# The MLP of a hybrid decoder step taken by groups of four token tiles: 512 moving columns in the up projection

## The chip, the cores and the metric

The kernel runs on the 8 cores of one Trainium2 chip, the same program on each, every core with its own part of the batch. A core has five engines with queues of their own: TensorE (PE, matrix products; PEld is its weight load), VectorE (DVE), ScalarE (ACT), GpSimd (POOL) and SyncE (SP, which here only issues transfers). Engines meet through semaphores alone. The metric is the device time of the slowest core in microseconds (us), the median of several executions. Lower is better.

## The reference

One layer of a decoder step: a retention branch and a state-space branch, merged by gates into `merged`, and then an MLP. All of it is modulated by a vector `c`. What the change touches is the last part, for 17 tiles of 128 tokens per core (16 prompt tiles of one sequence, and one tile of 16 short decode sequences), with D = 1024 and a hidden width of 4096, and beside it the retention state that the decode sequences return:

```python
    x = x + gt1 * jnp.einsum('bld,de->ble', merged, w_out)
    h2 = rms_norm(x, norm2_g) * (1 + sc2) + sh2
    ff = jnp.einsum('blf,fd->bld', jnp.square(jax.nn.relu(jnp.einsum('bld,df->blf', h2, w_up))), w_down)
    x = x + gt2 * ff
    ...
    y_prompt = rms_norm(yp, norm_f_g)
    y_sample = rms_norm(ys, norm_f_g)
```

## The kernel before

The program is written engine by engine; what stands in one engine's function is executed in that order, and each instruction waits for the semaphore counts written ahead of it. Three stages follow each other: stage 1 goes over the 17 tiles (projections, retention, state space), stage 2 goes over them again (gates, output projection, second norm), stage 3 is the MLP. Stage 2 leaves for every tile T the transposed, normed activations h2 (bf16, 256 KB) in the DRAM tensor `h2d` and the residual x1 (f32, 512 KB) in `x1d`, since the on-chip arena is full.

Stage 3 before, per tile T:

- **SP** loads `h2d[T]` into one of two buffers `hT2` (L2448), and `x1d[T]` into one of three buffers `x13` (L2458). `load_h2(T)` waits until the up projection of tile T-2 is done (`f_up`), and stands three tiles ahead of the store of the result in SP's order.
- **PE** runs `up_F(T)`: 8 blocks of 4 chunks of the hidden width. A chunk is 8 matmuls (over D) with 128 columns of `w_up` as weights and the tile's 128 tokens as moving columns (L1061), so 256 matmuls per tile. The blocks go round four PSUM banks, 2 to 5.
- **ACT** takes the ReLU of a block out of PSUM (L1390), **DVE** squares it (L1928) into one of two hidden buffers `hid2`.
- **PE** runs `down_F(T)`: 64 matmuls with 128 hidden units x 128 tokens as weights and 512 columns of `w_down` as moving data (L1075), into banks 6 and 7. The first two tiles are done together in `down_F01` (L1091), by quarters of `w_down` as these land.
- **The end of a tile, `end_F(T)`**: DVE multiplies by the gate gt2 (L1955, counts `f_ga`) and adds x1 (L1958), ACT sums the squares (L1398), DVE and POOL work out the norm's factor (L1962, L2210), DVE scales into the buffer `yo` (L1968, counts `f_yo`), SP stores it to `yout` (L2497).

PE's order is up(T+1), then down(T): while the end of tile T-1 runs on the other engines, PE has the next up projection in front of it.

The weights `w_up` and `w_down` are loaded and cast by transfers that POOL issues during stage 2 and at its end; the four quarters of `w_down` go into places of weights that stage 2 still reads, so they are issued last (L538). Beside the MLP the decode sequences' states are updated, one small step on PE (`state_dec`, 4 matmuls, L1105), with `Vm_F` and `Rn_F` on DVE, a load of the old state and a store of the new one on SP (L2465, L2469).

Of the kernel before, what the change touches and what calls it, by code (L numbers as in the profile page):

```python
# [110 lines left out]
def build_program(cd):  # L111
# [53 lines left out]
    with es:  # L165
# [181 lines left out]
        hid0 = AR.alloc([32, 128], BF16)  # L347
        rl2 = [AR.alloc([512], BF16) for _ in range(2)]
        Rn2 = [AR.alloc([4, 128], F32)]
# [4 lines left out]
        yo = AR.alloc([D], F32)  # L354
        AR.at(SPEC)
        x13 = [x2[0], x2[1], AR.alloc([D], F32)]
        gt2P = AR.alloc([D], F32)
        hid1 = AR.alloc([32, 128], BF16)
        gt2D = AR.alloc([D], F32)
        gfb = AR.alloc([D], F32)  # L360
        hbB = AR.alloc([D], BF16)
        junkB = AR.alloc([D], F32)
        Vm = [AR.alloc([512], BF16) for _ in range(2)]
        hid2 = [hid0, hid1]
        AR.at(S5W + 24 * KB)
        Rn2.append(AR.alloc([4, 128], F32))

# [136 lines left out]
        d_h2 = [sem("d_h2%d" % i) for i in range(2)]  # L504
        d_x1 = [sem("d_x1%d" % i) for i in range(3)]
# [5 lines left out]
        f_dh = sem("f_dh")  # L511
# [55 lines left out]
        def up_block(T, pos):  # L567

            return (pos + 4) % 8 if T == 2 else pos

        def seqs_of(T):

            return {3: (0, 1), 4: (2, 3), 5: (4, 5)}.get(T, (T,) if 6 <= T <= 15 else ())
# [5 lines left out]
        def pe_program(e):  # L579
# [465 lines left out]
            def up_F(T, lo=0, hi=8):  # L1045
                e.wait_ge(d_h2[T % 2], 16 * (T // 2 + 1))
                for pos in range(lo, hi):
                    f4 = up_block(T, pos)
                    i = 8 * T + pos
# [8 lines left out]
                    for fi in range(4):  # L1058
                        f = f4 * 4 + fi
# [4 lines left out]
            F_ORDER = list(range(16, 32)) + list(range(16))  # L1064

            def down_F(T):
                if T == NT - 1:
                    e.wait_ge(g_Rn, 16)
                else:
                    e.wait_ge(f_ga, T)  # L1070
                e.wait_ge(f_hid, 8 * T + 8)
                b = 0 if T == NT - 1 else 6
                for hf in range(2):
                    for i, f in enumerate(F_ORDER):
                        ins = e.matmul(bank(b + hf), lhsT=hid2[T % 2][:, f, :], rhs=wdn(f)[:, hf * 512:(hf + 1) * 512], start=i == 0, stop=i == 31)  # L1075

                    if hf == 1 or T == NT - 1:
                        ins.then_inc(f_dn, 1)

            def down_F01(chunks):  # L1080

                e.wait_ge(p_ba, NT)
                e.wait_ge(n_hT, 2 * NT)
                e.wait_ge(f_hid, 16)
                for c in chunks:
                    e.wait_ge(d_wdn[c], 32 if c < 3 else 48)
                    for T in range(2):
                        for hf in range(2):
                            for i in range(c * 8, c * 8 + 8):
                                f = F_ORDER[i]  # L1090
                                ins = e.matmul(bank((6 if T == 0 else 0) + hf), lhsT=hid2[T][:, f, :], rhs=wdn(f)[:, hf * 512:(hf + 1) * 512], start=i == 0, stop=i == 31)  # L1091
                        if c == 3:
                            ins.then_inc(f_dn, 1)
                        if c == 1 and T == 0:
                            ins.then_inc(f_dh, 1)

            def state_dec(b_):

                e.wait_ge(g_Vm, b_ + 1)
                if b_ >= 2:  # L1100
                    e.wait_ge(g_Rn, b_ - 1)
                else:
                    e.wait_ge(f_ga, 2)
                for h in range(4):
                    ins = e.matmul(bank(b_ % 2)[:, h * 128:(h + 1) * 128], lhsT=krd[:, h, :], rhs=Vm[b_ % 2][:, h * 128:(h + 1) * 128], start=True, stop=True)  # L1105
                ins.then_inc(g_kv, 1)

            up_F(0)
            front_2(16, 1)
            up_F(1)  # L1110
            down_F01((0, 1))
            up_F(2, 0, 4)
            down_F01((2, 3))
            up_F(2, 4, 8)
            for T in range(2, NT):
                if T + 1 < NT:
                    up_F(T + 1)
                for b_ in seqs_of(T):
                    state_dec(b_)
                down_F(T)  # L1120

        def act_program(e):
# [259 lines left out]
            def up_F(T, lo=0, hi=8):  # L1382
                for pos in range(lo, hi):
                    i = 8 * T + pos
# [7 lines left out]
            def end_F(T):  # L1392
# [3 lines left out]
                else:  # L1396
                    e.wait_ge(p_mrg, 2 * NT)
                e.activation(out=hbB, in_=junkB, func=AF.Square, accum_out=stat[:, 24:25]).then_inc(n_sq, 1)  # L1398

            up_F(0)  # L1400
            front2_hT(16, 1)
            up_F(1)
            up_F(2, 0, 4)
            end_F(0)
            up_F(2, 4, 8)
            end_F(1)
            for T in range(2, NT):
                if T + 1 < NT:
                    up_F(T + 1)
                    end_F(T)  # L1410
            T = NT - 1
            for hf in range(2):
# [4 lines left out]
                e.activation(out=hbB[:, c], in_=junkB[:, c], func=AF.Square, accum_out=stat[:, 24 + 3 * hf:25 + 3 * hf]).then_inc(n_sq, 1)  # L1417

        def dve_program(e):
# [495 lines left out]
            def up_F(T, lo=0, hi=8):  # L1915
                for pos in range(lo, hi):
                    f4 = up_block(T, pos)
                    i = 8 * T + pos
                    e.wait_ge(f_rl, i + 1)
                    if T == 1 and pos == 0:  # L1920
                        e.wait_ge(n_sq, 2 * NT)
                    if T == 2 and pos == 0:
                        e.wait_ge(f_dh, 1)
                    if T == 2 and pos == 4:
                        e.wait_ge(f_dn, 1)
                    if T >= 3 and pos == 0:
                        e.wait_ge(f_dn, T - 1)
                    e.tensor_tensor(out=hid2[T % 2][:, f4 * 4:(f4 + 1) * 4, :].rearrange("p a b -> p (a b)"), in0=rl2[i % 2], in1=rl2[i % 2], op=MUL).then_inc(f_hid, 1)  # L1928
# [9 lines left out]
            def Rn_F(b_):  # L1938
# [5 lines left out]
                for h in range(4):  # L1944
                    ins = e.scalar_tensor_tensor(out=Rn2[s2][:, h, :], in0=R0f[s2][:, h, :], scalar=float(cd[1][h]), in1=bank(s2)[:, h * 128:(h + 1) * 128], op0=MUL, op1=ADD)
                ins.then_inc(g_Rn, 1)

            def end_F(T):
                e.wait_ge(f_dn, T + 1)
                e.wait_ge(d_gt2, 160)  # L1950
                if T >= 1:
                    e.wait_ge(f_yo, T)
                    e.wait_ge(n_sq, 2 * NT + T)
                b = 0 if T == 1 else 6
                e.tensor_tensor(out=junkB, in0=PS[:, 512 * b:512 * (b + 2)], in1=gt2D if T == PD else gt2P, op=MUL).then_inc(f_ga, 1)  # L1955
                e.wait_ge(f_ga, T + 1)
                e.wait_ge(d_x1[T % 3], 16 * (T // 3 + 1))
                e.tensor_tensor(out=junkB, in0=junkB, in1=x13[T % 3], op=ADD).then_inc(f_x2, 1)  # L1958
# [5 lines left out]
                if T >= 1:  # L1964
                    e.wait_ge(d_y, 16 * T)
                else:
                    e.wait_ge(s_Q, 16)
                e.scalar_tensor_tensor(out=yo, in0=junkB, scalar=stat[:, 26:27], in1=gfb, op0=MUL, op1=MUL).then_inc(f_yo, 1)  # L1968

            up_F(0)  # L1970
            up_F(1)
            up_F(2, 0, 4)
            end_F(0)
            up_F(2, 4, 8)
            end_F(1)
            for T in range(2, NT):
                for b_ in seqs_of(T):
                    Vm_F(b_)
                if T + 1 < NT:
                    up_F(T + 1)  # L1980
                for b_ in seqs_of(T):
                    Rn_F(b_)
                if T < NT - 1:
                    end_F(T)
# [3 lines left out]
            e.wait_ge(n_sq, 2 * NT + T)  # L1988
            for hf in range(2):
                c = slice(hf * 512, hf * 512 + 512)  # L1990
                e.wait_ge(f_dn, T + 1 + hf)
                e.tensor_tensor(out=junkB[:, c], in0=bank(hf), in1=gt2P[:, c], op=MUL).then_inc(f_ga, 1)
                e.wait_ge(f_ga, T + 1 + hf)
                if hf == 0:
                    e.wait_ge(d_x1[T % 3], 16 * (T // 3 + 1))
                e.tensor_tensor(out=junkB[:, c], in0=junkB[:, c], in1=x13[T % 3][:, c], op=ADD).then_inc(f_x2, 1)
# [6 lines left out]
            e.wait_ge(d_y, 16 * T)  # L2003
            for hf in range(2):
                c = slice(hf * 512, hf * 512 + 512)
                e.scalar_tensor_tensor(out=yo[:, c], in0=junkB[:, c], scalar=stat[:, 26:27], in1=gfb[:, c], op0=MUL, op1=MUL).then_inc(f_yo, 1)
# [205 lines left out]
        def sp_program(e):  # L2212
# [228 lines left out]
            def load_h2(T):  # L2441
                if T < 2:
                    e.wait_ge(p_gs, 2 * (15 + 2 * T))
                    e.wait_ge(d_h2s, 16 * 2)
# [169 lines left out]
```

## Time and profile before

| what | value |
|---|---|
| device time, median of 3 executions | 1178.94 us (1178.92 to 1179.91) |
| span of the profiled execution, slowest core (core 2) | 1177.4 us |
| spans of the eight cores | 1161.9 to 1177.4 us |
| PE busy | 1024.4 us, 87% of the span |
| DVE, ACT, POOL busy | 46%, 34%, 22% of the span |
| stage 3 on PE, first up projection to the last down matmul | 678.8 to 1169.4 us |

The profiled execution's span lies 1.5 us under the median of the executions timed without a profile. Matmuls are pipelined: the duration printed for one is not its price, the distance between the starts of two is. Times within the span are counted from its start.

### The profile page before, as it was taken

Reading aid. Unit: us, or ns where it says so; the run is one execution under the profiler, and the core shown is the slowest. Engines: PE = TensorE matmul, PEld = TensorE weight load, DVE = VectorE, ACT = ScalarE, POOL = GpSimd, SP = SyncE. Lnnn points to the kernel's source line nnn. Section 1 sums busy time; section 2 is a strip of 40 time slices with the busy share of each in tenths; the row PEclk is TensorE's granted clock in tenths of the full one; section 3 lists DMA queues with packets and bytes.
Section 4 is the critical chain, followed back from the end, with each engine's and each line's share of the span. In section 5 each row is a group of like instructions: output and inputs, shape, how many; then the busy total and the mean of one; then the engine's idle time right before and its main releaser. Section 6 shows DMA issues by size and latency. Waiting matters only on the chain.

```text
span 1177.4 us, 31682 instructions; the slowest of 8 cores (1161.9 to 1177.4 us)
## 1 busy us (share of the span) xinstructions
PE 1024.4 (87%) x12315; PEld 758.8 (64%) x12388; DVE 536.6 (46%) x1032; ACT 399.5 (34%) x880; POOL 258.3 (22%) x266
## 2 busy tenths in 40 slices
PE   0448879777688689999999997999999999999997
PEld 0325446555454668888888795677777777777773
DVE  3523776757568647674544420233332222322222
ACT  1215377754454324443344351122212212111110
POOL 1724334533434224241222210000000000000000
PEclk9979899887899989999999999999999999999998
DMA  9985378962873945434985599312221221222100
GB/s 174 170 151 117 81 147 156 203 123 54 172 125 82 201 110 157 145 102 125 214 189 154 149 209 219 86 52 92 86 94 66 64 65 64 71 68 73 53 29 36
DMA packets 115922, 139.21 MB, mean 118 GB/s; under 512 B 53032, under 2 KB 74152, under 8 KB 115776
## 3 DMA queue, kind: packets, MB, share of 16 engines
q0 software_dynamic: 26608, 45.62, 24.6%
q1 hardware_dynamic: 84272, 84.88, 24.5%
q10 hardware_dynamic: 4896, 6.69, 1.6%
q8 instruction: 101, 1.65, 0.6%
q14 instruction: 45, 0.37, 0.1%
HBM read 144.23 MB, written 38.54 MB: 155 GB/s over the span
## 4 chain that ended last, share of the span: by engine, by line
PE 65%; DMA 11%; DVE 9%; POOL 6%; issue 5%; another core or an unknown queue 1%; ACT 1%; DVEq 0%; SPq 0%; POOLq 0%; ACTq 0%
PE PS L1061 18%; PE PS L1075 17%; PE PS L954 5%; PE PS L932 5%; PE PS L914 5%; DMA arena<-w_down 4%; POOL arena L2024 3%; PE PS L999 2%; PE PS L980 2%; DMA arena<-ysd 2%; DMA ysd<-arena 2%; DMA arena<-xin 2%; DVE arena L1431 2%; PE PS L641 2%; PE PS L621 2%
## 5 line engine op out<-in xcount | busy, mean ns | idle before, releaser
L1061 PEld LDWEIGHTS PS<-arena 128*128 128x128 bf16 x4352 | 244.3, 98 | 3.5
L1061 PE MATMUL PS<-arena 128*128 128x128 bf16 x4352 | 245.8, 219 | 0.0
L1075 PE MATMUL PS<-arena 128*128 128x512 bf16 x931 | 205.7, 379 | 1.5
L1075 PEld LDWEIGHTS PS<-arena 128*128 128x128 bf16 x960 | 93.3, 98 | 110.0
L1390 ACT ACTIVATE arena<-PS 128x512 bf16<-128x512 f32 x136 | 77.7, 594 | 125.7 <-PE PS L1061 85.7
L1147 ACT ACTIVATE arena<-PS,arena 128x128 bf16<-128x128 bf16 x256 | 92.9, 476 | 69.5 <-PE PS L595 54.5
L2210 POOL TENSOR_TENSOR arena<-arena 128x1 f32<-128x1 f32 x17 | 9.3, 549 | 476.9 <-DVE arena L1962 465.2
L1928 DVE TENSOR_TENSOR arena<-arena 128x512 bf16<-128x512 bf16 x136 | 56.3, 423 | 113.2 <-ACT arena L1390 112.3
L1955 DVE TENSOR_TENSOR arena<-PS,arena 128x1024 f32<-128x1024 f32 x16 | 19.6, 1224 | 187.4 <-PE PS L1075 171.2
L1398 ACT ACTIVATE arena<-arena 128x1024 bf16<-128x1024 f32 x16 | 16.9, 1057 | 252.9 <-DVE arena L1958 252.9
L641 PE MATMUL PS<-arena 128*128 128x512 bf16 x266 | 64.2, 397 | 17.3 <-ACT arena L1258 17.0
L621 PE MATMUL PS<-arena 128*128 128x512 bf16 x255 | 68.5, 429 | 7.8 <-DVE arena L1755 2.9
L954 PE MATMUL PS<-arena 128*128 128x512 bf16 x267 | 61.7, 385 | 3.0 <-DVE arena L1859 2.8
L914 PE MATMUL PS<-arena 128*128 128x128 bf16 x1088 | 63.6, 219 | 0.0
L932 PE MATMUL PS<-arena 128*128 128x128 bf16 x1088 | 63.5, 219 | 0.0
L932 PEld LDWEIGHTS PS<-arena 128*128 128x128 bf16 x1088 | 61.5, 98 | 0.2
L914 PEld LDWEIGHTS PS<-arena 128*128 128x128 bf16 x1088 | 61.3, 98 | 0.3
L2166 POOL TENSOR_TENSOR arena<-arena 128x1024 f32<-128x1024 f32 x17 | 39.9, 2347 | 95.4 <-DVE arena L1844 95.4
L641 PEld LDWEIGHTS PS<-arena 128*128 128x128 bf16 x272 | 26.8, 102 | 51.5 <-issue 25.2
L621 PEld LDWEIGHTS PS<-arena 128*128 128x128 bf16 x272 | 29.2, 110 | 42.8 <-issue 21.5
L595 PE MATMUL PS<-arena 128*128 128x128 bf16 x272 | 23.7, 237 | 38.0 <-DVE arena L1595 38.0
L954 PEld LDWEIGHTS PS<-arena 128*128 128x128 bf16 x272 | 26.7, 99 | 34.9 <-issue 4.9
(200 smaller groups left out, 1504.6 us busy)
## 6 DMA issues: line engine op xcount, KB each, us to landing
arena<-xin SPq DMA_DIRECT2D x34, 512.0 KB, 7.7
x1d<-arena SPq DMA_DIRECT2D x17, 512.0 KB, 4.7
arena<-x1d SPq DMA_DIRECT2D x17, 512.0 KB, 4.3
arena<-w_in POOLq DMA_DIRECT2D x4, 2048.0 KB, 29.3
arena<-w_ada POOLq DMA_DIRECT2D x8, 1024.0 KB, 13.8
arena<-w_up POOLq DMA_DIRECT2D x8, 1024.0 KB, 13.4
arena<-w_down POOLq DMA_DIRECT2D x4, 2048.0 KB, 44.3
yout<-arena SPq DMA_DIRECT2D x16, 512.0 KB, 2.9
```

Source lines behind the costliest of these rows:

```text
L621: ins = e.matmul(bank(j), lhsT=hT[:, k, :], rhs=wQK[:, k, j * 512:(j + 1) * 512], start=k == 0, stop=k == 7)
L641: ins = e.matmul(bank(2 + j), lhsT=hT[:, k, :], rhs=wVG[:, k, j * 512:(j + 1) * 512], start=k == 0, stop=k == 7)
L914: ins = e.matmul(bank(hh)[:, mi * 128:(mi + 1) * 128], lhsT=wG[:, k, m * 128:(m + 1) * 128], rhs=hT[:, k, :], start=k == 0, stop=k == 7)
L932: ins = e.matmul(bank(2 + hh)[:, mi * 128:(mi + 1) * 128], lhsT=wG[:, k, 1024 + m * 128:1024 + (m + 1) * 128], rhs=hT[:, k, :], start=k == ...
L954: ins = e.matmul(bank(6 + hf), lhsT=mrg2[T % 2][:, k, :], rhs=wout[:, k, hf * 512:(hf + 1) * 512], start=k == 0, stop=k == 7)
L1061: ins = e.matmul(bank(2 + i % 4)[:, fi * 128:(fi + 1) * 128], lhsT=wup[k][:, f * 128:(f + 1) * 128], rhs=hT2[T % 2][:, k, :], start=k == 0 ...
L1075: ins = e.matmul(bank(b + hf), lhsT=hid2[T % 2][:, f, :], rhs=wdn(f)[:, hf * 512:(hf + 1) * 512], start=i == 0, stop=i == 31)
L1147: ins = e.activation(out=dst[:, k, :], in_=bankbf(b)[:, k * 128:(k + 1) * 128], func=AF.Identity, scale=scale_[:, k, 0:1], bias=shift_[:, ...
L1390: e.activation(out=rl2[i % 2], in_=bank(2 + i % 4), func=AF.Relu).then_inc(f_rl, 1)
L1928: e.tensor_tensor(out=hid2[T % 2][:, f4 * 4:(f4 + 1) * 4, :].rearrange("p a b -> p (a b)"), in0=rl2[i % 2], in1=rl2[i % 2], op=MUL).then_i ...
L2024: done(e.tensor_tensor(out=o, in0=a, in1=b, op=op))
L2166: e.tensor_tensor(out=x2[n % 2], in0=battn, in1=x2[n % 2], op=ADD).then_inc(p_x1, 1)
```

## The change

The 17 tiles are taken as four groups of four and one of one (`GROUPS`). The activations h2 of a whole group are loaded into one buffer `hTq` (8 KB a partition, one copy of it), and the up projection runs with the four tiles' 512 tokens as moving columns: 32 blocks a group of 8 matmuls each, one PSUM bank a block. The squared hidden activations of four tiles stay on chip in 32 pieces `hidc` that lie in buffers which stage 2 has left. Then the down projection goes tile by tile, with its PSUM banks alternating between 6, 7 and 0, 1. The 17th tile keeps the old form. The state steps of the decode sequences go one before each down projection, in banks 4 and 5. To make room, x1 has one buffer (`x1q`) in place of three, gt2 has one for the prompt's and the decode tile's rows in turn, and the product, the norm's scratch and the result share one (`junkB`).

```diff
+        GROUPS = [(0, 1, 2, 3), (4, 5, 6, 7), (8, 9, 10, 11), (12, 13, 14, 15), (16,)]
...
-            def up_F(T, lo=0, hi=8):
-                e.wait_ge(d_h2[T % 2], 16 * (T // 2 + 1))
+            def up_F(g, lo, hi):
+                quad = len(GROUPS[g]) == 4
+                e.wait_ge(d_h2, 16 * (GROUPS[g][-1] + 1))
...
+                    if quad:
                         for k in range(8):
-                            ins = e.matmul(bank(2 + i % 4)[:, fi * 128:(fi + 1) * 128], lhsT=wup[k][:, f * 128:(f + 1) * 128], rhs=hT2[T % 2][:, k, :], start=k == 0, stop=k == 7)
+                            ins = e.matmul(bank(2 + i % 4), lhsT=wup[k][:, pos * 128:(pos + 1) * 128], rhs=hTq[:, :, k, :], start=k == 0, stop=k == 7)
...
-            up_F(0)
+            up_F(0, 0, 8)
             front_2(16, 1)
-            up_F(1)
-            down_F01((0, 1))
-            up_F(2, 0, 4)
-            down_F01((2, 3))
-            up_F(2, 4, 8)
-            for T in range(2, NT):
-                if T + 1 < NT:
-                    up_F(T + 1)
-                for b_ in seqs_of(T):
-                    state_dec(b_)
-                down_F(T)
+            up_F(0, 8, 32)
+            for g in range(5):
+                if g >= 1:
+                    up_F(g, 0, up_banks(g))
+                for j, T in enumerate(GROUPS[g]):
+                    if T < 16:
+                        state_dec(T)
+                    down_F(g, j)
...
+                e.wait_ge(f_rl, 32 * (b_ // 4 + 1))
                 for h in range(4):
-                    ins = e.matmul(bank(b_ % 2)[:, h * 128:(h + 1) * 128], lhsT=krd[:, h, :], rhs=Vm[b_ % 2][:, h * 128:(h + 1) * 128], start=True, stop=True)
+                    ins = e.matmul(bank(4 + b_ % 2)[:, h * 128:(h + 1) * 128], lhsT=krd[:, h, :], rhs=Vm[b_ % 2][:, h * 128:(h + 1) * 128], start=True, stop=True)
...
+            def load_h2(g):
+                if g == 0:
+                    e.wait_ge(p_bs, 2 * 13)
                 else:
-                    e.wait_ge(f_up, 8 * (T - 1))
-                    e.wait_ge(d_h2s, 16 * (T + 1))
-                e.dma_start(out=hT2[T % 2].rearrange("p a b -> p (a b)"), in_=h2d[T]).then_inc(d_h2[T % 2], 16)
+                    e.wait_ge(f_up, 32 * g)
+                e.wait_ge(d_h2s, 16 * (GROUPS[g][-1] + 1))
+                for j, T in enumerate(GROUPS[g]):
+                    e.dma_start(out=hTq[:, j].rearrange("p a b -> p (a b)"), in_=h2d[T]).then_inc(d_h2, 16)
...
+            for g in range(5):
+                if g >= 1:
+                    load_h2(g)
+                for T in GROUPS[g]:
+                    if T < NT - 1:
+                        store_Rn(T)
+                        if T + 2 < 16:
+                            load_R0f(T + 2)
+                        e.wait_ge(f_yo, T + 1)
+                        e.dma_start(out=yout[T], in_=junkB).then_inc(d_y, 16)
+                        load_x1(T + 1)
...
+                    if T == PD - 1:
+                        load_gt(1, 1, gt2P, d_gt2)
+                    if T == PD:
+                        load_gt(1, 0, gt2P, d_gt2)
```

`load_x1(T)` now waits for `f_yo` of the tile before (the one buffer); in `down_F` the first tile waits for all four quarters of `w_down` at once; PD = 8 is the decode tile, T = 16 the last prompt tile.

**SP where a tile of the loop ends, before.** One tile's stretch of SP's queue in stage 3 (tile 3; L2497 is the store of the result, L2458 the load of x1, L2448 the load of h2, L2469 and L2465 the state's store and load):

```order
L2448 DMA arena<-h2d 128x1024 [waits f_up,d_h2s]
L2469 DMA o_rets<-arena 128x512 [waits g_Rn]
L2465 DMA arena<-sret 128x512 [waits g_Rn]
L2469 DMA o_rets<-arena 128x512 [waits g_Rn]
L2465 DMA arena<-sret 128x512 [waits g_Rn]
L2497 DMA yout<-arena 128x1024 [waits f_yo]
L2458 DMA arena<-x1d 128x1024 [waits f_x2]
```

**SP where the first group ends, in the changed program.** Tile 3's part, then the load of the second group, then tile 4 (L2465 and L2461 are the state's store and load, L2486 the result's store, L2454 the load of x1, L2446 that of h2):

```order
L2465 DMA o_rets<-arena 128x512 [waits g_Rn]
L2461 DMA arena<-sret 128x512 [waits g_Rn]
L2486 DMA yout<-arena 128x1024 [waits f_yo]
L2454 DMA arena<-x1d 128x1024 [waits f_yo]
L2446 DMA arena<-h2d 128x1024 [waits f_up,d_h2s]
L2446 DMA arena<-h2d 128x1024 x3
L2465 DMA o_rets<-arena 128x512 [waits g_Rn]
```

The load of h2 has moved: it stood ahead of tile T's result for tile T+3, and stands now behind the store of the result of the group's last tile and behind the x1 load, all four tiles of it in a row.

**PE about tiles 2 and 3, before.** The end of up(2), down(2) and the start of up(3) (L1061 is up, L1075 down):

```order
L1061 MATMUL PS<-arena 128x128 [waits f_rl]
L1061 MATMUL PS<-arena 128x128 x31
L1075 MATMUL PS<-arena 128x512 [waits f_ga,f_hid]
L1075 MATMUL PS<-arena 128x512 x63
L1061 MATMUL PS<-arena 128x128 [waits d_h20,f_rl]
L1061 MATMUL PS<-arena 128x128 x31
```

**PE where the first group ends, in the changed program.** Tiles 2 and 3 of the first group, then the up projection of the second (L1113 is the state's step, L1101 down, L1078 up with 512 columns; `d_h2q` counts the landed loads of h2):

```order
L1113 MATMUL PS<-arena 128x128 [waits g_Vm,g_Rn,f_rl]
L1113 MATMUL PS<-arena 128x128 x3
L1101 MATMUL PS<-arena 128x512 [waits f_ga]
L1101 MATMUL PS<-arena 128x512 x63
L1078 MATMUL PS<-arena 128x512 [waits d_h2q,f_rl,g_Rn]
L1078 MATMUL PS<-arena 128x512 x7
```

Before, an up projection with its own load stood between any two down projections; now four down projections stand in a row, and the up projection behind them waits for all four loads of its group.

## Rows read from the trace of the kernel before

**Rows 1.** Page, the chain that ended last, share of the span by engine.

```profile
PE 65%; DMA 11%; DVE 9%; POOL 6%; issue 5%; another core or an unknown queue 1%; ACT 1%; DVEq 0%; SPq 0%; POOLq 0%; ACTq 0%
```

**Rows 2.** Timeline of PE, stage 3: start, us, instructions, idle before and its releaser.

```profile
678.81 14.46 PE L1061 MATMUL PS<-arena 128*128 128x128 bf16 x256
693.55 14.46 PE L1061 MATMUL PS<-arena 128*128 128x128 bf16 x256
709.75 13.76 PE L1091 MATMUL PS<-arena 128*128 128x512 bf16 x62 [1.75 <-DVE arena L1928]
...
734.85 8.38 PE L1091 MATMUL PS<-arena 128*128 128x512 bf16 x31 [4.19 <-DMA arena<-w_down]
744.30 7.07 PE L1091 MATMUL PS<-arena 128*128 128x512 bf16 x31 [1.07 <-DMA arena<-w_down]
...
843.57 14.46 PE L1061 MATMUL PS<-arena 128*128 128x128 bf16 x256
...
914.74 0.39 PE L1105 MATMUL PS<-arena 128*128 128x128 bf16 x4
915.18 13.76 PE L1075 MATMUL PS<-arena 128*128 128x512 bf16 x62
928.78 14.46 PE L1061 MATMUL PS<-arena 128*128 128x128 bf16 x256
943.07 0.39 PE L1105 MATMUL PS<-arena 128*128 128x128 bf16 x4
...
1141.82 27.57 PE L1075 MATMUL PS<-arena 128*128 128x512 bf16 x125
```

**Rows 3.** Chain in order of time, one piece of stage 2 (start, us, what).

```profile
426.39 1.79 PE PS L999 x32
```

**Rows 4.** Timeline of DVE and SP, end of tile 0, then of tile 3.

```profile
748.09 1.23 DVE L1955 TENSOR_TENSOR arena<-PS,arena 128x1024 f32<-128x1024 f32 x1 [16.16 <-PE PS L1091]
...
753.17 1.28 DVE L1968 SCALAR_TENSOR_TENSOR arena<-arena 128x1024 f32<-128x1024 f32 x1 [0.90 <-POOL arena L2210]
754.54 0.34 SPq L2497 DMA_DIRECT2D yout<-arena  x1
754.98 0.37 SPq L2458 DMA_DIRECT2D arena<-x1d  x1
...
844.04 1.23 DVE L1955 TENSOR_TENSOR arena<-PS,arena 128x1024 f32<-128x1024 f32 x1 [11.72 <-PE PS L1075]
```

**Rows 5.** DMA issues, 753 to 763 us: count, KB, us from issue to landing.

```profile
yout<-arena SPq DMA_DIRECT2D x1, 512.0 KB, 2.9
arena<-x1d SPq DMA_DIRECT2D x1, 512.0 KB, 4.0
arena<-h2d SPq DMA_DIRECT2D x1, 256.0 KB, 2.7
```

**Rows 6.** Windows: engines' busy us, granted clock, DMA share, GB/s.

```profile
670.00:671.00 1.00, 1.00 (x22) 1.00 (x20) 0.79 (x2) 0.58 (x2) 0.00 (x0) 1.00 0.96 385
756.00:757.00 1.00, 1.00 (x22) 1.00 (x19) 0.22 (x1) 0.12 (x1) 0.00 (x0) 1.00 1.16 324
```

**Rows 7.** Timeline of SP: transfers issued in a row (start, us).

```profile
860.16 0.34 SPq L2469 DMA_DIRECT2D o_rets<-arena  x1
861.62 0.38 SPq L2465 DMA_DIRECT2D arena<-sret  x1
...
715.43 4.48 SPq L2348 DMA_DIRECT2D arena<-gtd  x8
```

**Rows 8.** Windows about the wait for w_down, core 2 and then core 0.

```profile
732.00:738.00 6.00, 3.15 (x8) 1.35 (x10) 0.00 (x0) 0.00 (x0) 0.00 (x0) 0.72 1.13 223
732.00:738.00 6.00, 5.60 (x15) 2.04 (x16) 0.00 (x0) 0.00 (x0) 0.00 (x0) 0.54 1.08 195
```

**Rows 9.** SP's DMA queue from 675 to 744.3 us: packets, MB, share of 16 engines.

```profile
q1 hardware_dynamic: 1984, 5.24, 24.8%
```

**Rows 10.** Timeline of ACT, the last ReLU of tile 1.

```profile
708.16 0.60 ACT L1390 ACTIVATE arena<-PS 128x512 bf16<-128x512 f32 x1 [1.19 <-PE PS L1061]
```

More of the change, by code:

```diff
@@ L346, in build_program @@
         AR.at(WK)
-        hid0 = AR.alloc([32, 128], BF16)
+        hTq = AR.alloc([4, 8, 128], BF16)
         rl2 = [AR.alloc([512], BF16) for _ in range(2)]
-        Rn2 = [AR.alloc([4, 128], F32)]
+        Vm = [AR.alloc([512], BF16) for _ in range(2)]
         assert AR.off <= S5W
@@ L503, in build_program @@
         d_wdn = [d_wQK, d_wVG, d_wU, d_wG]
-        d_h2 = [sem("d_h2%d" % i) for i in range(2)]
-        d_x1 = [sem("d_x1%d" % i) for i in range(3)]
+        d_h2 = sem("d_h2q")
+        d_x1 = sem("d_x1q")
         d_gt2 = sem("d_gt2")
@@ L1064, in pe_program @@
[L1064 to L1068, printed above, removed]
-                else:
-                    e.wait_ge(f_ga, T)
-                e.wait_ge(f_hid, 8 * T + 8)
-                b = 0 if T == NT - 1 else 6
+                            ins = e.matmul(bank(2 + i % 4), lhsT=wup[k][:, pos * 128:(pos + 1) * 128], rhs=hTq[:, :, k, :], start=k == 0, stop=k == 7)
+                    else:
+                        for fi in range(4):
+                            f = pos * 4 + fi
+                            for k in range(8):
+                                ins = e.matmul(bank(2 + i % 4)[:, fi * 128:(fi + 1) * 128], lhsT=wup[k][:, f * 128:(f + 1) * 128], rhs=hTq[:, 0, k, :], start=k == 0, stop=k == 7)
@@ L1073, in down_F @@
+                    ins.then_inc(f_up, 1)
+            def down_F(g, j):
+                T = GROUPS[g][j]
+                if T == 0:
+                    e.wait_ge(p_ba, NT)
+                    for c in range(4):
+                        e.wait_ge(d_wdn[c], 32 if c < 3 else 48)
+                elif T == 1:
+                    e.wait_ge(n_hT, 2 * NT)
+                else:
+                    e.wait_ge(f_ga, T - 1)
+                b = down_bank(T)
                 for hf in range(2):
-                    for i, f in enumerate(F_ORDER):
-                        ins = e.matmul(bank(b + hf), lhsT=hid2[T % 2][:, f, :], rhs=wdn(f)[:, hf * 512:(hf + 1) * 512], start=i == 0, stop=i == 31)
+                    for f in range(32):
+                        if j == 0 and hf == 0 and f % 8 == 0:
+                            e.wait_ge(f_hid, 32 * g + (f + 8) * up_banks(g) // 32)
+                        ins = e.matmul(bank(b + hf), lhsT=hid_of(g, j, f), rhs=wdn(f)[:, hf * 512:(hf + 1) * 512], start=f == 0, stop=f == 31)
@@ L1077, in down_F @@
                     if hf == 1 or T == NT - 1:
                         ins.then_inc(f_dn, 1)
[L1080 to L1095, printed above, removed]
@@ L1379, in act_program, with up_F @@
             sq_2(16)
[L1382 removed]
+            def up_F(g, lo, hi):
                 for pos in range(lo, hi):
[L1384 removed]
+                    i = 32 * g + pos
                     e.wait_ge(f_up, i + 1)
@@ L1963, in end_F @@
                 e.wait_ge(n_rs, 2 * NT + T + 1)
[L1964 to L1984, printed above, removed]
+                e.scalar_tensor_tensor(out=junkB, in0=x1q, scalar=stat[:, 26:27], in1=gfb, op0=MUL, op1=MUL).then_inc(f_yo, 1)
+            up_F(0, 0, 24)
+            Vm_F(0)
+            up_F(0, 24, 32)
+            for g in range(5):
+                if 1 <= g <= 3:
+                    up_F(g, 0, 24)
+                    Vm_F(4 * g)
+                    up_F(g, 24, 32)
+                if g == 4:
+                    up_F(g, 0, 8)
+                for T in GROUPS[g]:
+                    if T < NT - 1:
+                        Rn_F(T)
+                        if T % 4 < 3:
+                            Vm_F(T + 1)
+                        end_F(T)
             T = NT - 1
             e.wait_ge(f_yo, T)
-            e.wait_ge(n_sq, 2 * NT + T)
+            e.wait_ge(d_y, 16 * T)
             for hf in range(2):
```

170 lines of the change are left out of this document (74 added, 96 removed).

## Prediction

> **What bounds the kernel now.** The chain that ended last comes first: PE holds 65% of it [rows 1], so the question for stage 3 is what PE does and what it waits for. The timeline of PE answers it [rows 2]: from 744.30 us on one product follows the other and no row carries a wait. A down projection of a tile takes 915.18 to 928.78, that is 13.60 us; an up projection 928.78 to 943.07, 14.29 us; a state step 914.74 to 915.18, 0.44 us. Divided by their counts, a matmul with 512 columns costs 13.60 / 64 = 212.5 ns, one with 128 columns 14.29 / 256 = 55.8 ns, so four narrow ones cost 223.3 ns. Only the start of the stage has waits: 1.75 us for DVE, 4.19 and 1.07 us for quarters of `w_down`. Behind the last matmul lies an end that the change leaves alone: it starts 27.2 us after 1141.82, at 1169.0, and 8.4 us later the span is over.
>
> **The wide up projection.** Of the 17 tiles 16 go wide: four groups of 256 matmuls at 212.5 ns, 4 x 54.4 = 217.6 us, in place of 16 x 14.29 = 228.6 us. Gain 11.0 us. The trace of before has no matmul whose moving columns come in four separate pieces of 128. The nearest row is L999, whose 128 columns come in eight pieces of 16: 1.79 us for 32, 55.9 ns each [rows 3], no slower than the plain ones. So nothing is added; the other bound is that nothing is gained, 11.0 us more.
>
> One rule would make this term far larger. The Trainium skill, TensorE: Matmul & The Clock Gate, section Back-to-back issue gap, gives a sustained stream of weight load and matmul about 81 ns a matmul at 128 columns and 131 ns at 512. By these figures the sum would hold an estimated gain of 16 x 256 x 81 - 4 x 256 x 131 ns = 198 us here. The trace does not agree: the same kernel's streams run at 55.8 and 212.5 ns [rows 2].
>
> **The start.** Up(0) starts at 678.81 as before: its loads stand in the same place of SP's order, four in a row instead of two, and the two more are 0.5 MB, 1.5 us at the 350 GB/s used below. No row of PE shows a wait for them before, so I take this as hidden; the bound is 1.5 us, and it would then come off the wait for `w_down`. PE then does 54.4 us of up projection and the 0.45 us of transposes that lie between 678.81 + 14.29 and 693.55 [rows 2], and reaches 733.7. The first state step now waits for the ReLU of the last block (`f_rl`), because it uses that block's bank. The price is read at the end of up(1): its last slot ends at 693.55 + 14.29 = 707.84, ACT's ReLU runs 708.16 to 708.76 [rows 10], and PE took 0.46 us from a releaser's end to its own start at 709.75; so 709.2, a wait of 1.4 us. With the state step PE asks for `w_down` at 735.5. All four quarters are wanted at once, and before, the last one let PE go at 744.30. What is competing for the DMA engines shrinks: SP's queue moved 5.24 MB in that time at 24.8% of the engines, 17.2 us, or 3.3 us a MB [rows 9]. Of this fall away two of three x1 loads, two h2 loads and the decode rows of gt2, 2.0 MB: 6.6 us, if the time goes to `w_down`. I take 737.7 for the first down matmul; the bounds are 735.5 (no wait) and 744.3 (no relief).
>
> **The ends of groups.** This is the term that decides. The loads of the next group's h2 stand behind the result's store of the group's last tile in SP's order, and that store waits for `f_yo`, the end of the tile's end. Call t0 the moment when PE could start the next product. DVE starts its first step 0.47 us later (844.04 against 843.57), and from that step to the issue of the store it is 6.45 us (748.09 to 754.54), with ACT, DVE and POOL free of other work as they will be here [rows 4]. So the store goes out at t0 + 6.92, the x1 load 0.44 later, and then the four h2 loads at 0.49 us each (three further issues took 860.16 to 861.62 [rows 7]): 7.85 to 9.3. Before, all this lay beside the next up projection; now that cover is gone, since the next up projection is what waits for the loads, and ACT and DVE have nothing in front of them either.
>
> When do they land? The least is 2.7 us behind the last issue, as one alone took [rows 5]: t0 + 12.0. But 2 MB stand in the queue. The store and the x1 load, 1.05 MB, were landed 0.44 + 4.0 = 4.44 us after the first issue [rows 5]; the h2 loads are 1.05 MB more, at 324 to 385 GB/s in the busy microseconds [rows 6], middle 350: 3.0 us. Sum t0 + 6.92 + 7.44 = 14.4. I take that, being nearest to these very transfers; the worst is the 195 to 223 GB/s of the time beside `w_down` [rows 8], say 200, t0 + 16.6.
>
> Between groups two and three SP also issues the eight pieces of gt2 for the decode tile, 0.56 us each [rows 7], 4.5 us, ahead of the h2 loads: last issue 13.8, landed 16.5 (by bytes, 2.6 MB, 15.9). Worst, at 200 GB/s, 19.2. Ahead of the 17th tile only one h2 load follows: 6.92 + 4.44 + 0.75 = 12.1, least 10.6. In all 14.4 + 16.5 + 14.4 + 12.1 = 57.4 us; the least, 12.0 + 15.9 + 12.0 + 10.6 = 50.5, the worst 16.6 + 19.2 + 16.6 + 12.7 = 65.1.
>
> After such a wait PE starts at half clock. When it waited for `w_down`, the granted clock fell to 0.5 (1.2 GHz) and came back to 2.4 GHz under work; the same number of matmuls took core 2 8.38 us behind the wait and 7.07 at 744.30 [rows 2], 1.3 lost. Core 0 worked 5.60 of 6 us at a mean clock of 0.54, core 2's mean in that stretch was 0.72 [rows 8]; at half speed 5.6 us lose 2.8. I take the middle, 2.1 each, 8.4 for four (5.2 to 11.2; a slower clock can't give time back).
>
> **What costs nothing.** The one x1 buffer: its load goes out at t0 + 7.36 and lands at 11.4, while the next tile's end needs it at 13.60 + 0.44 + 0.47 + 1.23 = 15.7; cover is the down projection of 13.60 us, and were it late, PE would still not wait, as its banks alternate. The same holds for the shared result buffer (store landed at 9.8) and for gt2's reload behind the decode tile. DVE's squares and ACT's ReLUs per block stay the same in number and lie beside 1.7 us of matmuls each.
>
> **The sum.** From the first down matmul at 737.7: 17 down projections 231.2; up projections of three groups 163.2 and of the 17th tile 14.3; 15 state steps 6.6; the `f_rl` wait of three more groups 4.2; ends of groups 57.4; half clock 8.4. Together 485.3: PE's last slot ends at 1223.0, plus 8.4 gives a span of 1231.4. The median lay 1.5 us above the profiled span: **1233 us**, 4.6% slower. The same sum for before, from 744.30 to 1169.0, is 424.7.
>
> **The rivals.**
> - *The group's loads lie under the last down projection.* Were the h2 loads out before t0, 57.4 + 8.4 us would go and the time be 1167, faster by 1%. The sign turns where the four ends cost less than 11.8 us together, 3 us each. For it: the queue is idle most of that time. Against it: SP's order, and one buffer that the loads must not touch earlier than the up projection's end. 2%.
> - *A wide matmul costs hardly more than a narrow one*, because what paces the stream is the weight load and not the columns. At the narrow pace of 55.8 ns the 1024 wide ones would take 57.1 us and not 217.6, and the time be 1072. For it: a saving in the number of weight loads is all that the change makes on PE. Against it: the down projection, with 512 columns and a new weight each time, goes at 212.5 ns [rows 2]. 1%. The section Back-to-back issue gap of the Trainium skill's TensorE: Matmul & The Clock Gate leads that way with its 131 ns.
> - *The waits are shorter than taken*, each 2.7 us behind its last issue or less, and the clock is back soon: 50.5 + 5.2 and `w_down` at 735.5 give 1221; below 1215 only with a shorter end of tile too. Slower all the same, 6% for below 1215.
> - *Eight cores in step*: all of them load at the same moment and get half the rate of [rows 6], and `w_down` gets no relief: 65.1 + 11.2 and 744.3, 1250; above 1253 if the wide stream gains nothing too, 1261. 8%.
> - *The wide stream gains nothing* because of its four pieces: 1244. Inside the range.
> - *The grouping does nothing either way*: gains and waits cancel within 0.2%. 1%.
>
> **Numbers.** 81% for a time between 1215 and 1253, which takes in the bounds above; 6% below it and slower, 8% above it. A change of less than 0.2% (2.4 us) could hardly be told from none by timing this kernel. Faster 4% (the first two rivals and 1% for what I do not see), same 1%, slower 95%.
>
> **What would show it.** In the profile after: four PE waits of 12 to 17 us ahead of an up projection, released by the loads of h2, the second the longest; half clock behind each; up projections of a group in 54.4 us; SP's loads of h2 issued 7 to 8 us after the last down matmul; a wait for `w_down` of some 2 us. The prediction is wrong if the loads of h2 leave before the result's store, or if PE shows waits inside a group.

## The result and the profile after

The changed kernel takes 1238.8 us (median of 4, 1235.92 to 1239.76) against 1178.93 us for the kernel before on the same chips: a ratio of 1.0503, 95% interval [1.0482, 1.0524]. It is 5.0% slower; 1233 us had been forecast, with 1215 to 1253 as the range. The profiled execution has a span of 1238.2 us on its slowest core (core 3), 60.8 us more than the kernel before.

The timeline of PE in stage 3 of the changed kernel shows where the time goes (L1078 is the wide up projection, L1113 the state step, L1101 down, L1083 the up projection of the 17th tile; start, us, and in brackets the idle time before with its releaser):

```profile
675.88 13.98 PE L1078 MATMUL PS<-arena 128*128 128x512 bf16 x64
690.14 41.60 PE L1078 MATMUL PS<-arena 128*128 128x512 bf16 x192
732.63 0.38 PE L1113 MATMUL PS<-arena 128*128 128x128 bf16 x4 [0.89 <-ACT arena L1395]
735.80 15.66 PE L1101 MATMUL PS<-arena 128*128 128x512 bf16 x64 [2.78 <-DMA arena<-w_down]
751.30 0.39 PE L1113 MATMUL PS<-arena 128*128 128x128 bf16 x4
751.52 13.98 PE L1101 MATMUL PS<-arena 128*128 128x512 bf16 x64
765.33 0.39 PE L1113 MATMUL PS<-arena 128*128 128x128 bf16 x4
...
779.59 13.98 PE L1101 MATMUL PS<-arena 128*128 128x512 bf16 x64
808.83 58.28 PE L1078 MATMUL PS<-arena 128*128 128x512 bf16 x256 [15.26 <-DMA arena<-h2d]
...
941.92 58.30 PE L1078 MATMUL PS<-arena 128*128 128x512 bf16 x256 [17.60 <-DMA arena<-h2d]
...
1072.66 57.79 PE L1078 MATMUL PS<-arena 128*128 128x512 bf16 x256 [15.23 <-DMA arena<-h2d]
...
1200.40 16.05 PE L1083 MATMUL PS<-arena 128*128 128x128 bf16 x256 [12.58 <-DMA arena<-h2d]
1216.29 13.98 PE L1101 MATMUL PS<-arena 128*128 128x512 bf16 x64
```

Where [rows 2] carry no wait from 744.30 us on, four stand here, 60.7 us together, each at the end of a group and each released by a load of h2. The other cores show nearly the same: the three long ones sum to 47.5 to 49.1 us, the fourth is 12.4 to 12.7. That this is also the growth of the span is chance: the slow clock behind the waits adds some 10 us, the wide up projections take 7.7 off, and smaller terms make up the rest. Inside the groups the only waits are 0.89 us for ACT ahead of a group's first state step and, in the first group, 2.78 us for `w_down`, and the forecast had both: the single x1 and result buffers cost PE nothing. And the up projections behind the waits are slow: 57.8 to 58.3 us on this core, where one without a wait takes 55.42 (the run with early loads, below).

What fills the first of the four waits is told by DVE and SP of the changed kernel. A matmul's slot runs from its start to the start of the next, and a down projection of 64 slots takes 765.33 - 751.52 = 13.81 us (the 13.98 printed runs on to the end of the last record). So the last slot of tile 3's down projection ends at 779.59 + 13.81 = 793.40:

```profile
793.88 1.23 DVE L1957 TENSOR_TENSOR arena<-PS,arena 128x1024 f32<-128x1024 f32 x1 [6.85 <-PE PS L1101]
...
799.00 1.28 DVE L1966 SCALAR_TENSOR_TENSOR arena<-arena 128x1024 f32<-128x1024 f32 x1 [0.87 <-POOL arena L2208]
800.36 0.34 SPq L2486 DMA_DIRECT2D yout<-arena  x1
800.79 0.38 SPq L2454 DMA_DIRECT2D arena<-x1d  x1
801.33 2.13 SPq L2446 DMA_DIRECT2D arena<-h2d  x4
```

The same steps as in [rows 4], 6.48 us from DVE's start to the store's issue, but then they lay beside the next up projection. The store goes out 6.96 us after the end of the slot, the loads of h2 from 7.93 on, and PE goes on at 808.83, 15.4 us after it. The DMA issues from 800 to 809 us of the changed kernel (count, KB, us from issue to landing) answer to [rows 5]:

```profile
arena<-h2d SPq DMA_DIRECT2D x4, 256.0 KB, 4.9
yout<-arena SPq DMA_DIRECT2D x1, 512.0 KB, 3.0
arena<-x1d SPq DMA_DIRECT2D x1, 512.0 KB, 4.3
```

The wait and what comes behind it, by windows (length, busy us of PE, PEld, DVE, ACT, POOL, then the granted clock, DMA share, GB/s):

```profile
794.00:808.80 14.80, 0.00 (x0) 0.00 (x1) 3.77 (x4) 1.15 (x2) 0.55 (x1) 0.62 0.42 142
808.80:814.00 5.20, 5.17 (x13) 1.85 (x14) 0.43 (x1) 0.60 (x1) 0.00 (x0) 0.50 0.00 0
814.00:868.00 54.00, 53.11 (x245) 23.80 (x244) 13.06 (x32) 18.51 (x31) 0.00 (x0) 0.99 0.00 1
```

While PE is idle the granted clock falls to half; the first 5.2 us of work then go at 0.50 (1.2 GHz), and the rest of the group's up projection at 0.99 (2.4 GHz but for its first moment).

### The profile page after: what moved, and what is told of

It reads as the page before. It is cut to its first block, busy times and chain, and to the rows that moved or that the text cites. A ratio compares the mean times of both kernels' runs of the same rounds, so it can differ in the third digit from the quotient of the medians.

```text
span 1238.2 us, 25564 instructions; the slowest of 8 cores (1225.5 to 1238.2 us)
## 1 busy us (share of the span) xinstructions
PE 1038.0 (84%) x9316; PEld 634.5 (51%) x9316; DVE 541.0 (44%) x1032; ACT 404.5 (33%) x880; POOL 257.7 (21%) x266
## 4 chain that ended last, share of the span: by engine, by line
PE 68%; DVE 9%; DMA 7%; POOL 5%; issue 5%; ACT 2%; another core or an unknown queue 1%; SPq 1%; DVEq 1%; POOLq 0%; ACTq 0%
PE PS L1101 19%; PE PS L1078 19%; PE PS L970 5%; PE PS L948 5%; PE PS L930 4%; POOL arena L2022 2%; PE PS L1015 2%; PE PS L996 2%; DMA ysd<-arena 2%; PE PS L637 2%; DMA arena<-xin 2%; DVE arena L1432 2%; PE PS L657 2%; DMA arena<-h2d 2%; DMA retd<-arena 1%
## 5 line engine op out<-in xcount | busy, mean ns | idle before, releaser
L1078 PE MATMUL PS<-arena 128*128 128x512 bf16 x1024 | 229.9, 388 | 48.1 <-DMA arena<-h2d 48.1
L1101 PE MATMUL PS<-arena 128*128 128x512 bf16 x1088 | 239.3, 381 | 2.8 <-DMA arena<-w_down 2.8
L1078 PEld LDWEIGHTS PS<-arena 128*128 128x128 bf16 x1024 | 101.7, 100 | 175.4 <-issue 60.5
L1101 PEld LDWEIGHTS PS<-arena 128*128 128x128 bf16 x1088 | 106.1, 98 | 128.7 <-issue 5.4
L1928 DVE TENSOR_TENSOR arena<-arena 128x512 bf16<-128x512 bf16 x136 | 57.8, 425 | 220.2 <-ACT arena L1395 220.1
L1395 ACT ACTIVATE arena<-PS 128x512 bf16<-128x512 f32 x136 | 81.0, 597 | 205.1 <-PE PS L1078 182.6
L637 PE MATMUL PS<-arena 128*128 128x512 bf16 x272 | 75.3, 439 | 11.8 <-ACT arena L1228 7.1
L657 PE MATMUL PS<-arena 128*128 128x512 bf16 x272 | 65.9, 398 | 13.4 <-ACT arena L1263 13.4
L970 PE MATMUL PS<-arena 128*128 128x512 bf16 x272 | 63.9, 390 | 2.6 <-DVE arena L1860 2.6
L930 PE MATMUL PS<-arena 128*128 128x128 bf16 x1088 | 63.6, 219 | 0.0
L948 PE MATMUL PS<-arena 128*128 128x128 bf16 x1088 | 63.5, 219 | 0.0
L948 PEld LDWEIGHTS PS<-arena 128*128 128x128 bf16 x1088 | 61.5, 98 | 0.2
L930 PEld LDWEIGHTS PS<-arena 128*128 128x128 bf16 x1088 | 61.3, 98 | 0.3
L637 PEld LDWEIGHTS PS<-arena 128*128 128x128 bf16 x272 | 29.4, 111 | 51.2 <-issue 31.0
L611 PE MATMUL PS<-arena 128*128 128x128 bf16 x272 | 24.0, 240 | 36.6 <-DVE arena L1596 36.4
L657 PEld LDWEIGHTS PS<-arena 128*128 128x128 bf16 x272 | 26.8, 102 | 48.0 <-issue 21.5
L1432 DVE TENSOR_TENSOR arena<-arena 128x16 f32<-128x16 f32 (+5 forms) x61 | 42.7, 700 | 10.7 <-ACT arena L1130 2.7
## 6 DMA issues: line engine op xcount, KB each, us to landing
arena<-w_up POOLq DMA_DIRECT2D x8, 1024.0 KB, 12.1
```

What stands on the lines that cost most here:

```text
L637: ins = e.matmul(bank(j), lhsT=hT[:, k, :], rhs=wQK[:, k, j * 512:(j + 1) * 512], start=k == 0, stop=k == 7)
L657: ins = e.matmul(bank(2 + j), lhsT=hT[:, k, :], rhs=wVG[:, k, j * 512:(j + 1) * 512], start=k == 0, stop=k == 7)
L930: ins = e.matmul(bank(hh)[:, mi * 128:(mi + 1) * 128], lhsT=wG[:, k, m * 128:(m + 1) * 128], rhs=hT[:, k, :], start=k == 0, stop=k == 7)
L948: ins = e.matmul(bank(2 + hh)[:, mi * 128:(mi + 1) * 128], lhsT=wG[:, k, 1024 + m * 128:1024 + (m + 1) * 128], rhs=hT[:, k, :], start=k == ...
L970: ins = e.matmul(bank(6 + hf), lhsT=mrg2[T % 2][:, k, :], rhs=wout[:, k, hf * 512:(hf + 1) * 512], start=k == 0, stop=k == 7)
L1078: ins = e.matmul(bank(2 + i % 4), lhsT=wup[k][:, pos * 128:(pos + 1) * 128], rhs=hTq[:, :, k, :], start=k == 0, stop=k == 7)
```

## The experiments

The theory on trial: the loads of the next group's h2 stand behind the last tile's end in SP's order, nothing covers them there, and PE pays the end of the tile, the transfers in the queue and a slow restart. The first rival: these loads are slow or collide with other transfers wherever they stand.

**Loads issued early.** In the changed kernel's SP loop the group's loads move to the start of a group's second tile:

```diff
             for g in range(5):
-                if g >= 1:
-                    load_h2(g)
                 for T in GROUPS[g]:
+                    if T % 4 == 1:
+                        load_h2(g + 1)
```

> The changed kernel, with one edit in SP's order: the four loads of the next group's h2 go out when the second tile of a group begins (their buffer is free once the group's up projection is done), ahead of the results of tiles 2 to 4 of the group. Theory (the loads stand behind the end of the group's last tile, and nothing covers them): the four waits of 15.3, 17.6, 15.2 and 12.6 us and the half clock behind them (2.8, 2.8, 2.3 and 1.6 us) go, about 70 us, so 1169 us, 0.8% faster than the kernel before. Rival (the loads themselves are slow or collide with stores and x1 loads, wherever they stand): waits of several us stay ahead of the up projections, or appear inside the groups, and the time stays above 1200 us.

Measured: 1169.04 us, ratio 0.9913 [0.9893, 0.9933] to the kernel before. PE's timeline of this run, about the ends of the groups:

```profile
735.85 15.32 PE L1101 MATMUL PS<-arena 128*128 128x512 bf16 x64 [2.42 <-DMA arena<-w_down]
...
779.30 13.98 PE L1101 MATMUL PS<-arena 128*128 128x512 bf16 x64
793.12 55.42 PE L1078 MATMUL PS<-arena 128*128 128x512 bf16 x256
849.43 0.38 PE L1113 MATMUL PS<-arena 128*128 128x128 bf16 x4 [0.89 <-ACT arena L1395]
...
905.58 55.42 PE L1078 MATMUL PS<-arena 128*128 128x512 bf16 x256
...
1018.04 55.42 PE L1078 MATMUL PS<-arena 128*128 128x512 bf16 x256
...
1130.50 14.46 PE L1083 MATMUL PS<-arena 128*128 128x128 bf16 x256
```

Up projection follows down projection without a gap, and each takes 55.42 us. The same transfers run under the down projections and nothing waits for them. One place in SP's order was worth 70 us; the theory stands, the rival falls.

**The same with narrow matmuls.** On top of the early loads, the group's up projection goes with 128 columns:

```diff
-                        for k in range(8):
-                            ins = e.matmul(bank(2 + i % 4), lhsT=wup[k][:, pos * 128:(pos + 1) * 128], rhs=hTq[:, :, k, :], start=k == 0, stop=k == 7)
+                        for j in range(4):
+                            for k in range(8):
+                                ins = e.matmul(bank(2 + i % 4)[:, j * 128:(j + 1) * 128], lhsT=wup[k][:, pos * 128:(pos + 1) * 128], rhs=hTq[:, j, k, :], start=k == 0, stop=k == 7)
```

> As the run with early loads, but the up projection of a group goes with 128 moving columns, four matmuls in place of each wide one, the grouping kept. Theory (a wide matmul costs 215.8 ns, a narrow one 55.8 ns): each of four groups takes 57.1 us in place of 55.2, so 7.5 us more than with early loads alone, about 1176 us, near the kernel before. Rival (the gain of 11.0 us that was predicted from 212.5 ns): 11 us more, 1180. Rival (the number of weight loads sets the pace): far more than 11 us slower.

Measured: 1175.42 us, ratio 0.9974 [0.9959, 0.999]. A group's up projection in its timeline:

```profile
792.98 57.34 PE L1079 MATMUL PS<-arena 128*128 128x128 bf16 x1024
```

57.34 against 55.42 us: 1.92 a group, 7.7 in all, as expected (7.5); the medians differ by some 6. So this is what the 512 columns are worth in this kernel, and both rivals fall. Having a quarter of the matmuls and of their weight loads saves a small fixed part of each: (57.34 - 55.42) us over 768 fewer is 2.5 ns.

**Loads ahead of the store.** The loads stay at the group's end, but go out first:

```diff
-                if g >= 1:
-                    load_h2(g)
...
                         e.wait_ge(f_yo, T + 1)
+                        if T % 4 == 3:
+                            load_h2(g + 1)
                         e.dma_start(out=yout[T], in_=junkB).then_inc(d_y, 16)
```

> The changed kernel with one edit: the four h2 loads of the next group stay behind the end of the group's last tile, but go out ahead of the result's store, the x1 load and the decode rows of gt2. Theory (a wait is the end of the tile, about 6.9 us, and then the transfers in the queue): only the part of the queue goes; four loads of 1 MB are landed some 4.5 us after the first issue, so waits of about 11.5 us, all three alike, and 9.6 us ahead of the 17th tile: 16 us less, 1222 us. Rival (the loads' own time is what counts, not the queue ahead of them): waits as in the changed kernel, 1239. Rival (the end of the tile is not part of the wait): waits under 6 us.

Measured: 1229.06 us, ratio 1.0429 [1.04, 1.0458]. PE's waits in this run:

```profile
PE PS L1078 <- DMA arena<-h2d: 40.6, 3, 13.7
PE PS L1083 <- DMA arena<-h2d: 10.0, 1, 10.0
```

The wait ahead of the third group is now like the others (13.56, 13.36 and 13.73), so what made it longer was the eight pieces of gt2 ahead of the loads, which stand at this end alone. But the gain is 10 us and not 16: the waits are some 2 us longer than expected. PE resumes 6.7 us after the first load's issue (801.67 to 808.33 at the first wait), not 4.5.

**Loads alone in the queue.** What was open is whether the store and the x1 load behind the four loads put their landing off. On top of the run above:

```diff
                         if T % 4 == 3:
                             load_h2(g + 1)
+                            e.wait_ge(f_up, 32 * (g + 1) + 1)
                         e.dma_start(out=yout[T], in_=junkB).then_inc(d_y, 16)
```

> The run with the loads ahead of the result's store, with one more edit: the store and the x1 load behind them are held back until the first block of the next up projection is done, so that the four loads are alone in the queue. There the fourth load took 5.0 us from issue to landing, though nothing stood ahead of it but the other three. Theory (transfers issued behind a load share the engines with it and put its landing off): 2.7 to 3.5 us for the fourth load, waits of 11.5 to 12 us in place of 13.6, some 5 us less in all than with the loads merely first, 1224. Rival (four loads in a row take that long by themselves): waits of 13.6 us as there, 1229.

Measured: 1227.18 us, ratio 1.0399 [1.0372, 1.0426], which the interval does not tell from the run above. On the slowest core the three waits are 13.83, 13.14 and 13.63 us:

```profile
PE PS L1078 <- DMA arena<-h2d: 40.6, 3, 13.8
PE PS L1083 <- DMA arena<-h2d: 9.7, 1, 9.7
```

This core's waits are the longest of the eight: the three sum to 36.9 to 40.6 us over the cores (38.9 to 41.6 in the run above), on the mean 38.2 against 40.2, that is 0.7 us a wait. The fourth load lands 4.2 us after its issue on the mean, against 4.9 in the run above and 2.7 to 3.5 by the theory. So the transfers behind the loads do put the landing off, but by 0.7 us; the larger part of the delay is there without them. Four loads in a row take most of that time by themselves. The windows of this run show how the first wait of its slowest core ends (columns as above), and then two microseconds in the middle of the third:

```profile
803.00:804.00 1.00, 0.00 (x0) 0.00 (x0) 0.00 (x0) 0.00 (x0) 0.00 (x0) 0.50 1.06 340
804.00:805.00 1.00, 0.00 (x0) 0.00 (x0) 0.00 (x0) 0.00 (x0) 0.00 (x0) 0.50 0.78 258
805.00:806.00 1.00, 0.00 (x0) 0.00 (x0) 0.00 (x0) 0.00 (x0) 0.00 (x0) 0.50 0.45 137
806.00:807.00 1.00, 0.00 (x0) 0.00 (x0) 0.00 (x0) 0.00 (x0) 0.00 (x0) 0.50 0.21 80
807.00:808.00 1.00, 0.00 (x0) 0.00 (x0) 0.00 (x0) 0.00 (x0) 0.00 (x0) 0.50 0.05 20
...
1059.00:1060.00 1.00, 0.00 (x0) 0.00 (x0) 0.00 (x0) 0.00 (x0) 0.00 (x0) 0.50 1.45 162
1060.00:1061.00 1.00, 0.00 (x0) 0.00 (x0) 0.00 (x0) 0.00 (x0) 0.00 (x0) 0.50 0.35 92
```

In the first wait the DMA engines' mean share sinks over four microseconds, from 1.06 to 0.05: most of them are done, a few are not (from 806.5 us on the trace has two packets in flight at a time), and PE waits for the last. In the third wait there is no such tail: there the rate drops in the middle, to 162 and 92 GB/s, and the transfers then end within a microsecond. So the lag of a few engines is one way in which the loads come late, and not the only one; why either happens stays open.

**PE kept busy in the waits.** The changed kernel, with matmuls that nobody reads behind each group's last down projection:

```diff
+                if g < 4:
+                    for x in range((66, 76, 66, 54)[g]):
+                        e.matmul(bank(3), lhsT=wup[0][:, 0:128], rhs=wup[1][:, 0:512], start=True, stop=True)
```

> The changed kernel with matmuls added whose results nobody reads: behind the last down projection of groups 1 to 4 PE runs 66, 76, 66 and 54 of them with 512 columns (14.2, 16.4, 14.2 and 11.7 us) into a free bank, inside the waits of 15.3, 17.6, 15.2 and 12.6 us. Theory (half clock behind the waits is what PE's idleness costs, a term of its own): the loads are waited for just as long, but the up projections behind them take 55.4 us each and 14.5 at full clock, 9.5 us less, 1229 us. Rival (the slow start behind the waits has another cause, or the loads slow down too): 1239 or more.

Measured: 1232.49 us, ratio 1.0454 [1.0416, 1.0492], some 6 us under the changed kernel, where 9.5 had been expected. PE's timeline of this run (L1128 are the added matmuls):

```profile
793.13 14.41 PE L1128 MATMUL PS<-arena 128*128 128x512 bf16 x66
808.27 55.41 PE L1078 MATMUL PS<-arena 128*128 128x512 bf16 x256 [0.73 <-DMA arena<-h2d]
...
920.73 16.57 PE L1128 MATMUL PS<-arena 128*128 128x512 bf16 x76
940.05 57.10 PE L1078 MATMUL PS<-arena 128*128 128x512 bf16 x256 [2.76 <-DMA arena<-h2d]
...
1194.32 14.45 PE L1083 MATMUL PS<-arena 128*128 128x128 bf16 x256 [0.79 <-DMA arena<-h2d]
```

The loads come as late as before (the second wait 1.6 us later on this core), but an up projection behind less than 1 us of idleness takes 55.41 us, as with early loads. Where the added matmuls were too few on this core and 2.76 us of idleness were left, it took 57.10. On all eight cores 30 of the 32 up projections behind a group's end ran at 55.41 or 14.45 us; the other slow one stood behind 3.73 us. So the slow start is a price of PE's idleness, apart from the wait. It was 9.7 us behind the four waits on the slowest core of the changed kernel; the slowest core of this run lost 1.7 us in its place.

**The better version.** Early loads, and two more waits taken away:

```diff
-                if T == 0:
-                    e.wait_ge(p_ba, NT)
-                    for c in range(4):
-                        e.wait_ge(d_wdn[c], 32 if c < 3 else 48)
+                if T == 0:
+                    e.wait_ge(p_ba, NT)
...
-                    for f in range(32):
+                    order = list(range(16, 32)) + list(range(16)) if g == 0 else list(range(32))
+                    for n, f in enumerate(order):
+                        if T == 0 and hf == 0 and n % 8 == 0:
+                            e.wait_ge(d_wdn[n // 8], 32 if n < 24 else 48)
...
+                    if hf == 0 and j == 0 and T < 16:
+                        state_dec(T)
...
-                    if T < 16:
+                    if T < 16 and j > 0:
                         state_dec(T)
                     down_F(g, j)
```

> The run with early loads and two more edits: the first down projection takes the quarters of w_down in the order in which they land and waits for each by itself, and the first state step of a group stands behind the first half of its first down projection, not ahead of it. Theory: the wait for w_down (2.8 us and 1.7 us of half clock) and four waits of 0.9 us go too, 7 to 8 us below the run with early loads: 1161 us, 1.5% faster than before. Rival (the last quarter lands so late that the wait only moves): half of that or less, 1166.

Measured: 1163.06 us, ratio 0.9856 [0.9834, 0.9878]: 1.4% faster than the kernel before. PE of the slowest core (core 1) has no wait left in stage 3; the first group in its timeline (L1102 down, L1116 the state step):

```profile
690.60 41.60 PE L1078 MATMUL PS<-arena 128*128 128x512 bf16 x192
732.04 7.07 PE L1102 MATMUL PS<-arena 128*128 128x512 bf16 x32
738.95 0.39 PE L1116 MATMUL PS<-arena 128*128 128x128 bf16 x4
739.17 7.07 PE L1102 MATMUL PS<-arena 128*128 128x512 bf16 x32
```

The last quarter of `w_down` is wanted 24 matmuls, 5.2 us, after the first and is there. On six of the eight cores the wait is gone; on core 4 0.3 us are left, and on core 5 2.2 us ahead of the last quarter, as the rival said. The medians differ by 6.0 us, against 7 to 8 expected; PE's stage 3 is 474.3 us long on the slowest core, against 482.5 in the run with early loads, 8.2 less.

## Why the prediction was right, and where its sizes were off

- **The mechanism** was the one forecast: the waits for h2 at the four ends of groups, the third group's the longest, with SP's loads issued 7.9 us after the last down slot (7.85 forecast). Moving that one place took 70 us away.
- **The ends of groups**: 57.4 us forecast; counted from slot to slot as the forecast did, 15.4, 17.8, 15.4 and 12.75, that is 61.4. The end of the tile was 6.96 (6.92 forecast). Two steps behind it were mis-sized. The sum let PE go on at the last landing, but PE's first matmul comes 0.35 to 0.38 us after it, 1.4 us at the four ends. And the last loads landed 15.1, 17.4, 15.0 and 12.4 us behind the slot's end, where 14.4, 16.5, 14.4 and 12.1 were forecast, 2.6 us more in all. Already the x1 load ahead of them landed late, at 11.7 and 12.4 at the first and third end against 11.4; why is not shown.
- **Half clock**: 8.4 us forecast; 2.9, 2.9, 2.4 and 1.6 against the undisturbed 55.42 and 14.46, 9.7 in sum on the slowest core and 6.5 to 8.5 on the seven others, so the 8.4 lies within the spread of the cores. Left out was the one behind the wait for `w_down`: the first down projection took 15.66 us against 13.98, 1.7 more. The forecast had a wait of about 2 us there and no clock to it.
- **The wide up projection**: 11.0 us of gain forecast, 7.7 measured. The mis-sized step is the 212.5 ns for a 512-column matmul. The row that it was read from has 62 records for 64 matmuls [rows 2]. One of the two missing ones stood at its start, so the row began one slot late (the other leaves a gap inside it). With all 64 recorded, the changed kernel has 765.33 - 751.52 = 13.81 us from one tile's down start to the next state step, 215.8 ns a matmul. The 0.2 us per tile that were taken off the down projection had been put on the state step (0.44 us forecast, 0.22 measured), so this pair of terms came out right, and only the up projection carried the error: 0.8 us a group.
- **The wait for the bank before the state step**: 1.4 us forecast, 1.06 from the slot's end (868.00 against 808.83 + 58.28 less the 0.17 by which the last matmul's record runs over its slot).
- **The start**: the first down matmul 58.9 us after the up projection's start forecast, 59.9 measured.
- **Rivals**: the loads did not lie under the down projection, and a wide matmul was not paced by its weight load. This case measured 55.8 and 215.8 ns, and the narrow run shows what the difference is worth, 7.7 us in the stage. The Trainium skill's TensorE: Matmul & The Clock Gate, section Back-to-back issue gap, has 81 and 131 ns for a sustained stream at 128 and 512 columns, and for a single matmul the columns over 2.4 GHz and 2.5 ns. The trace is against the first pair, from which 198 us of gain had been worked out, and agrees with the second formula, although these streams are sustained. The worst case of the eight cores in step did not come: the ends held 61.4 us and not 65.1, and `w_down` let PE go after 2.8 us.
- **The tail** was read too long by the same kind of miss: the row at 1141.82 has 125 records for 128 matmuls, so PE's last slot before ended at 1169.2, 8.2 us ahead of the end, and not at 1169.0; after the change the tail is 8.1.

The forecast sum ended 6.8 us of span short: 4.0 from the ends, 2.5 from the wide matmuls of the later groups, 1.7 and 1.3 from the clock, 1.0 from the start and 0.4 from down projections and state steps, less 1.0 from the bank and 0.3 from the tail; and less 2.9, by which this core happened to begin the stage earlier. So part of the closeness of 1233 to 1238.8 is luck: without that early start the sum would have been almost 10 us short, still within the range.

## What to carry to other kernels

When work is grouped, look for what was prefetched one piece ahead and ask which instruction of its queue it now stands behind: a load whose buffer is free early is still as late as the wait in front of it. Grouping also takes away the other work that covered the end of a piece, so price a group's border as end of piece, transfers and slow restart together, before counting what fewer, wider matmuls give. And count the records in a row before dividing by them: a missing first record moves its start.

## What the runs showed of the hardware that was not expected

- What a restart cost did not follow the length of the wait. In the changed kernel the up projections behind waits of 14.7 to 19.5 us took 56.75 to 58.32 us on the eight cores, 1.3 to 2.9 more than the undisturbed 55.42; on core 7 it was 2.9 behind a wait of 14.8 us and 2.0 behind one of 19.5. A short wait could cost as much or nothing: the first down projection took 15.66 us behind 1.76 us of wait for `w_down` on core 4 of the run with early loads, and 13.97, as without a wait, behind 1.87 us on core 5 of the run with the loads ahead of the store.
- On the eight cores of the run with the loads alone, a single load of 256 KB landed 2.4 to 2.9 us after its issue, and four in a row 4.7 to 6.6 us after the first issue: on the mean 2.6 and 5.5, about 1.0 us for each further one, 270 GB/s, where the busiest microsecond shown above has 340 GB/s.
- Moving columns in four separate pieces of 128 ran at the pace of contiguous ones. An up projection of a group, 256 such matmuls, takes 55.42 us less the 0.17 by which the last record runs over, 55.25; four down projections of 64 contiguous ones take 4 x 13.81 = 55.24.
